# Attention matmuls grouped by key tile, with query spans of up to 384 columns

## The edit

The unit of work is no longer a pair of key tile and 128-query block but a key tile with all query blocks of the output bank that see it: 128 or 256 queries in branch A's first two patterns, 128 to 384 in branch B. The third pattern of branch A keeps its 128 queries. A group is filled with units in order of key tile as long as they fit into 512 columns. The bias strip lies so that the span reads one contiguous stretch of it. Each unit has its own multiply on VectorE; ScalarE still merges neighbouring units with equal numbers of keys. The value matmul adds a unit's span into the output bank, units of even key tile first.

```diff
-        def attention(pairs_by_otile, evac_fn, look=3, hook=None):
+        def attention(otiles, evac_fn, look=3, hook=None):
             groups = []
-                flat = [(bi, pi, p) for bi, blk in enumerate(ot["blocks"]) for pi, p in enumerate(blk)]
-                gsz = ot.get("gsz", 4)
-                chunks = [flat[i:i + gsz] for i in range(0, len(flat), gsz)]
+                cur, used = [], 0
+                chunks = []
+                for u_ in ot["units"]:
+                    if used + u_["N"] > 512:
+                        chunks.append(cur)
+                        cur, used = [], 0
+                    cur.append((u_, used))
+                    used += u_["N"]
+                if cur:
+                    chunks.append(cur)
...
             def stage1(gi):
-                for j, (bi, pi, p) in enumerate(ch):
-                        psb[bk][0:M, cols], lhsT=p["k"], rhs=p["q"], start=True, stop=True),
+                for j, (u_, c0) in enumerate(ch):
+                        psb[bk][0:M, c0:c0 + N], lhsT=u_["k"], rhs=u_["q"], start=True, stop=True),
...
-                while j0 < len(ch):
-                    j1 = j0 + 1
-                    while (j1 < len(ch) and ch[j1][2]["M"] == ch[j0][2]["M"]
-                           and ch[j1][2]["ecol"] == ch[j1 - 1][2]["ecol"] + 128):
-                        j1 += 1
...
-                        out=pTs[pslot][0:M, j0 * 128:j1 * 128], in0=pTs[pslot][0:M, j0 * 128:j1 * 128],
-                        in1=Ebuf[0:M, eh, ec:ec + (j1 - j0) * 128], op=ALU.mult),
+                for (u_, c0) in ch:
+                    M, N = u_["M"], u_["N"]
+                    S.op("dve", lambda e, pslot=pslot, u_=u_, M=M, N=N, c0=c0: e.tensor_tensor(
+                        out=pTs[pslot][0:M, c0:c0 + N], in0=pTs[pslot][0:M, c0:c0 + N],
+                        in1=Ebuf[0:M, u_["eh"], u_["ecol"]:u_["ecol"] + N], op=ALU.mult),
...
             def stage2(gi):
-                order = sorted(range(len(ch)), key=lambda j: (ch[j][1], ch[j][0]))
+                order = sorted(range(len(ch)), key=lambda j: (ch[j][0]["kt"] % 2, ch[j][0]["kt"]))
-                        psb[ob][:, bi * 128:(bi + 1) * 128], lhsT=p["v"], rhs=pTs[pslot][0:M, j * 128:(j + 1) * 128],
+                        psb[ob][:, u_["ocol"]:u_["ocol"] + N], lhsT=u_["v"], rhs=pTs[pslot][0:M, c0:c0 + N],
...
+                    def mkunit(pat, r, kt, blks, b0, qtok_fn, step):
+                        bmin = min(blks)
+                        N = 128 * len(blks)
...
                     for Q in range(4):
-                            blocks.append([mkpair(0, 0, b + 1, 128 * b, 1, "t1"), mkpair(0, 0, b, 128 * b, 1, "t0")])
+                        for kt in range(4 * Q, 4 * Q + 5):
+                            blks = [b for b in (kt - 1, kt) if 4 * Q <= b <= 4 * Q + 3]
+                            units.append(mkunit(0, 0, kt, blks, 4 * Q, lambda b: 128 * b, 1))
                     for r in range(4):
-                            blocks.append([mkpair(1, r, b + 1, r + 4 * 128 * b, 4, "t1"), mkpair(1, r, b, r + 4 * 128 * b, 4, "t0")])
+                        for kt in range(5):
+                            blks = [b for b in (kt - 1, kt) if 0 <= b <= 3]
+                            units.append(mkunit(1, r, kt, blks, 0, lambda b, r=r: r + 4 * 128 * b, 4))
...
                     for Q in range(4):
-                            for dj, shift in ((1, 0), (0, 128), (-1, 256)):
-                                kt = b + dj
+                        for kt in range(max(4 * Q - 1, 0), min(4 * Q + 4, 15) + 1):
+                            blks = [b for b in (kt - 1, kt, kt + 1) if 4 * Q <= b <= 4 * Q + 3]
+                            N = 128 * len(blks)
+                            shift = {kt - 1: 0, kt: 128, kt + 1: 256}[bmin]
```

More of the change, by code:

```diff
@@ L444, in qk_proj @@
                 qk_flush()
-        def attention(pairs_by_otile, evac_fn, look=3, hook=None):
+        def attention(otiles, evac_fn, look=3, hook=None):
             groups = []
-            for oi, ot in enumerate(pairs_by_otile):
-                flat = [(bi, pi, p) for bi, blk in enumerate(ot["blocks"]) for pi, p in enumerate(blk)]
-                gsz = ot.get("gsz", 4)
-                chunks = [flat[i:i + gsz] for i in range(0, len(flat), gsz)]
+            for oi, ot in enumerate(otiles):
+                cur, used = [], 0
[8 more added lines that the diff above has]
+                    chunks.append(cur)
                 for ci, ch in enumerate(chunks):
@@ L455, in attention @@
             obank = {}
-            mul_ctr = [0]
             def stage1(gi):
@@ L461, in stage1 @@
                 pslot = gi % 4
-                for j, (bi, pi, p) in enumerate(ch):
-                    M = p["M"]
-                    cols = slice(j * 128, (j + 1) * 128)
-                    S.op("pe", lambda e, bk=bk, p=p, M=M, cols=cols: e.matmul(
-                        psb[bk][0:M, cols], lhsT=p["k"], rhs=p["q"], start=True, stop=True),
-                        reads=p["reads"], writes=[("ps", bk)], inc=(j == len(ch) - 1))
+                for j, (u_, c0) in enumerate(ch):
+                    M, N = u_["M"], u_["N"]
+                    S.op("pe", lambda e, bk=bk, u_=u_, M=M, N=N, c0=c0: e.matmul(
+                        psb[bk][0:M, c0:c0 + N], lhsT=u_["k"], rhs=u_["q"], start=True, stop=True),
+                        reads=u_["reads"], writes=[("ps", bk)], inc=(j == len(ch) - 1))
                 j0 = 0
@@ L470, in stage1 @@
                     j1 = j0
-                    while j1 < len(ch) and ch[j1][2]["M"] == ch[j0][2]["M"]:
+                    while j1 < len(ch) and ch[j1][0]["M"] == ch[j0][0]["M"]:
                         j1 += 1
-                    M = ch[j0][2]["M"]
-                    S.op("act", lambda e, bk=bk, pslot=pslot, j0=j0, j1=j1, M=M: e.activation(
-                        out=pTs[pslot][0:M, j0 * 128:j1 * 128], in_=psb[bk][0:M, j0 * 128:j1 * 128], func=AF.Exp),
+                    M = ch[j0][0]["M"]
+                    ca = ch[j0][1]
+                    cb = ch[j1 - 1][1] + ch[j1 - 1][0]["N"]
+                    S.op("act", lambda e, bk=bk, pslot=pslot, ca=ca, cb=cb, M=M: e.activation(
+                        out=pTs[pslot][0:M, ca:cb], in_=psb[bk][0:M, ca:cb], func=AF.Exp),
                         reads=[("ps", bk)], writes=[("pT", pslot)])
                     j0 = j1
-                j0 = 0
-                while j0 < len(ch):
-                    j1 = j0 + 1
-                    while (j1 < len(ch) and ch[j1][2]["M"] == ch[j0][2]["M"]
-                           and ch[j1][2]["ecol"] == ch[j1 - 1][2]["ecol"] + 128):
-                        j1 += 1
[L484 to L489, removed]
-                        out=pTs[pslot][0:M, j0 * 128:j1 * 128], in0=pTs[pslot][0:M, j0 * 128:j1 * 128],
-                        in1=Ebuf[0:M, eh, ec:ec + (j1 - j0) * 128], op=ALU.mult),
+                for (u_, c0) in ch:
+                    M, N = u_["M"], u_["N"]
+                    S.op("dve", lambda e, pslot=pslot, u_=u_, M=M, N=N, c0=c0: e.tensor_tensor(
+                        out=pTs[pslot][0:M, c0:c0 + N], in0=pTs[pslot][0:M, c0:c0 + N],
+                        in1=Ebuf[0:M, u_["eh"], u_["ecol"]:u_["ecol"] + N], op=ALU.mult),
                         reads=[("pT", pslot), "Ebuf"], writes=[("pT", pslot)])
-                    j0 = j1
                 state[gi] = pslot
@@ L497, in stage2 @@
                 oi, ch, last = groups[gi]
-                ot = pairs_by_otile[oi]
+                ot = otiles[oi]
                 first_in_bank = oi not in obank
@@ L503, in stage2 @@
                 pslot = state[gi]
-                order = sorted(range(len(ch)), key=lambda j: (ch[j][1], ch[j][0]))
+                order = sorted(range(len(ch)), key=lambda j: (ch[j][0]["kt"] % 2, ch[j][0]["kt"]))
                 for oi_, j in enumerate(order):
[L506 to L509, removed]
-                        psb[ob][:, bi * 128:(bi + 1) * 128], lhsT=p["v"], rhs=pTs[pslot][0:M, j * 128:(j + 1) * 128],
-                        start=st, stop=(pi == nb - 1), skip_group_check=True),
-                        reads=[("pT", pslot)] + p["vreads"], writes=[("ps", ob)], inc=(oi_ == len(ch) - 1))
+                    u_, c0 = ch[j]
+                    M, N = u_["M"], u_["N"]
+                    S.op("pe", lambda e, ob=ob, u_=u_, M=M, N=N, c0=c0, pslot=pslot, st=(first_in_bank and oi_ == 0): e.matmul(
+                        psb[ob][:, u_["ocol"]:u_["ocol"] + N], lhsT=u_["v"], rhs=pTs[pslot][0:M, c0:c0 + N],
+                        start=st, stop=True, skip_group_check=True),
+                        reads=[("pT", pslot)] + u_["vreads"], writes=[("ps", ob)], inc=(oi_ == len(ch) - 1))
                 if last:
@@ L636, in build @@
                     drow = slice(64, 128) if u == 0 else slice(0, 64)
-                    def mkpair(pat, r, j, qtok0, step, kind):
-                        tok0, st, M, i0 = tiles[tidx[(pat, r, j)]]
```

(59 more changed lines are left out.)

## The program it belongs to

```python
def banded_attention(q, k, v, bias, half, blk, sink=None):
    # q: (N, L, Hq, hd); |key-query| <= half (half <= blk); keys of three neighbouring blocks
    s = einsum('nbqkgd,nbjkd->nbkgqj', qb, kw) * (hd ** -0.5) + bias
    s = where(|rel| <= half and key in range, s, NEG_INF)
    pr = exp(s - m); den = sum(pr) (+ exp(sink - m))
    o = einsum('nbkgqj,nbjkd->nbqkgd', pr / den, vw)

# branch A: 8 heads of 64; windows (128,1), (512,4), (2048,16): half = 64 at strides 1, 4, 16,
#           the three combined by their softmax denominators
# branch B: 8 query heads on 2 key/value heads, half = 128, with a learned sink per head
merged = sigmoid(ga) * (ya @ W_A) + sigmoid(gb) * (yb @ W_B);  x = x + merged @ W_out
# then SwiGLU and a gated per-layer embedding
```

## The kernel as it stood

| | before |
|---|---|
| time, two runs | 3085.03 and 3226.12 us (median 3155.58) |
| profiled execution: time / span of the slowest core | 3092.91 us / 3091.3 us |
| spans of the 8 cores | 3065.6 to 3091.3 us |
| mean granted TensorE clock of the cores | 0.833 to 0.838 |
| TensorE (PE) busy | 2713.9 us, 88% of the span, 14430 instructions |
| weight loads (PEld) busy | 1335.0 us, 43% |
| VectorE (DVE) busy | 1397.8 us, 45%, 2839 instructions |
| ScalarE (ACT) busy | 1046.3 us, 34%, 2148 instructions |
| share of the chain of waits | PE 70%, DVE 9%, DMA 7%, ACT 6%, issue 6% |

### One profiled run, no edit

One profiled execution on the slowest core, in us unless ns is written; L12 is line 12 of the kernel. 1 busy time (PEld: TensorE's weight loads), 2 busy tenths in 40 slices (PEclk: granted clock), 3 DMA queues, 4 the chain that ended last, 5 costly groups with the idle time before them and its releaser, 6 DMA issues.

```text
span 3091.3 us, 44058 instructions; the slowest of 8 cores (3065.6 to 3091.3 us)
## 1 busy us (share of the span) xinstructions
PE 2713.9 (88%) x14430; PEld 1335.0 (43%) x14608; DVE 1397.8 (45%) x2839; ACT 1046.3 (34%) x2148; POOL 209.4 (7%) x214
## 2 busy tenths in 40 slices
PE   4888898889896999999778898888999889999978
PEld 4444444454342444444334444445544334444434
DVE  1465566464436112112665566555544531221265
ACT  1445545684122110110345544567611211011033
POOL 0300000000002000000230000000000110000020
PEclk7657766858998999999787766776699999999989
DMA  4302001100301313212321200001020032322222
GB/s 114 35 9 15 8 1 15 20 10 1 46 10 26 53 20 56 38 20 29 62 29 14 15 1 8 15 1 29 1 41 14 15 48 37 42 33 39 29 62 110
DMA packets 120524, 90.27 MB, mean 29 GB/s; under 512 B 43599, under 2 KB 113615, under 8 KB 120304
## 3 DMA queue, kind: packets, MB, share of 16 engines
q0 software_dynamic: 111056, 66.30, 16.4%
q1 hardware_dynamic: 9248, 21.14, 2.0%
HBM read 145.34 MB, written 8.39 MB: 50 GB/s over the span
## 4 chain that ended last, share of the span: by engine, by line
PE 70%; DVE 9%; DMA 7%; ACT 6%; issue 6%; POOL 1%; DVEq 0%; SPq 0%; ACTq 0%; POOLq 0%
PE ps L117 57%; PE ps L114 14%; DVE R L114 4%; ACT scr L114 3%; DMA ring<-w_ffn_up 3%; DVE hT L114 2%; DVE pT L114 2%; ACT pT L114 1%; DMA ring<-w_out 1%; DMA R<-x 1%; ACT R L114 1%; DMA ring<-w_in 1%; POOL sq_all L114 1%; DVEq L91 0%; DMA ring<-w_ffn_gate 0%
## 5 line engine op out<-in xcount | busy, mean ns | idle before, releaser
L117 PE MATMUL ps<-hT,ring 128*128 128x512 bf16 x4655 | 1122.0, 385 | 85.6 <-DMA ring<-w_in 31.3
L117 PEld LDWEIGHTS ps<-hT,ring 128*128 128x128 bf16 x4760 | 471.2, 99 | 660.6 <-issue 121.8
L114 ACT ACTIVATE scr<-ps 128x512 f32<-128x512 f32 (+1 forms) x560 | 322.7, 593 | 1177.6 <-PE ps L114 1137.5
L117 PE MATMUL ps<-R,ring 128*128 128x512 bf16 x2064 | 519.6, 385 | 32.7 <-DMA ring<-w_out 27.8
L114 DVE TENSOR_TENSOR R<-ps,scr 128x512 bf16<-128x512 f32 (+1 forms) x240 | 157.5, 687 | 560.5 <-PE ps L114 497.0
L114 ACT ACTIVATE pT<-ps 128x512 bf16<-128x512 f32 (+4 forms) x832 | 300.7, 421 | 249.2 <-PE ps L114 156.6
L114 DVE TENSOR_TENSOR pT<-pT,Ebuf 128x128 bf16<-128x128 bf16 (+3 forms) x1296 | 320.6, 260 | 139.2 <-ACT pT L114 51.4
L117 PE MATMUL ps<-pT,R 128*128 128x128 bf16 (+1 forms) x1504 | 263.3, 288 | 82.7 <-DVE pT L114 81.1
L117 PEld LDWEIGHTS ps<-R,ring 128*128 128x128 bf16 x2112 | 208.8, 99 | 290.6 <-issue 51.8
L117 PE MATMUL ps<-R 64*128 64x128 bf16 x1504 | 291.4, 304 | 12.5 <-DVE R L114 11.5
L114 DVE TENSOR_TENSOR xT<-ps,xT 128x512 f32<-128x512 f32 x256 | 165.3, 686 | 278.3 <-PE ps L114 244.0
(11 more groups left out here) (65 smaller groups left out, 1646.0 us busy)
## 6 DMA issues: line engine op xcount, KB each, us to landing
ring<-w_ffn_down POOLq DMA_DIRECT2D x16, 704.0 KB, 7.2
R<-x SPq DMA_DIRECT2D x16, 512.0 KB, 7.9
ring<-w_in POOLq DMA_DIRECT2D x8, 1024.0 KB, 10.9
ring<-w_ffn_gate POOLq DMA_DIRECT2D x8, 1024.0 KB, 9.5
ring<-w_ffn_up POOLq DMA_DIRECT2D x8, 1024.0 KB, 8.4
y<-R SPq DMA_DIRECT2D x16, 512.0 KB, 2.7
ring<-w_in POOLq DMA_DIRECT2D x24, 256.0 KB, 8.5
ring<-w_out POOLq DMA_DIRECT2D x4, 1024.0 KB, 9.6
```

The costliest lines, as they stand in the source:

```text
L114: self.prog[eng].append(lambda e, c=call, s=s: getattr(e, c[0])(*c[1], **c[2]).then_inc(s, 1))
L117: self.prog[eng].append(lambda e, c=call: getattr(e, c[0])(*c[1], **c[2]))
```

## Forecast, written ahead of the run

The prediction took TensorE's columns at 1.2 GHz to bind in attention. Of 42 us for added group changes it kept 25 to 30, gave back 5 to 10: about +20 on some 3090 us, likeliest 3110, range 3065 to 3165.

## On the chip

Run time went up by 0.86%.

| | before | after |
|---|---|---|
| time, median | 3087.18 us (27 runs) | 3116.34 us (29 runs) |
| ratio | | 1.0086, 95% interval 1.0067 to 1.0105 |
| profiled execution: span of the slowest core | 3091.3 us | 3114.8 us |
| spans of the 8 cores | 3065.6 to 3091.3 us | 3092.0 to 3114.8 us |

The kernel became slower by 0.86%, which is 26.5 us on 3087. (In some runs the cores of one die are granted a lower clock; the times here and in the experiments are medians of all runs and the ratios are of the undisturbed ones, so the two differ by up to 0.3%, and the 3155.58 us shown ahead of the change is the median of one undisturbed and one disturbed run.)

The account below looks back on a forecast made before the run.

Parts of the forecast that it names:

- Merging columns gives TensorE nothing: Attention, both layers: at 1.2 GHz the columns bind and all 2016 x 128 stay, so fewer matmuls save TensorE nothing.
- Each change of group costs 0.11 us: Attention on TensorE: the new group's first weight load is exposed; 192 more groups, two changes each, 42 us at most.
- Part of the cost falls into waits that are there already, and a shallower look-ahead makes such waits longer: Attention: 82.7 us of waits before value matmuls absorb part; look-ahead covers a quarter fewer columns; 25 to 30 of 42 us remain.
- ScalarE and VectorE give back 5 to 10 us: Attention: 832 exponentials become 784, 1296 multiplies 1248, at 0.1 to 0.2 us fixed cost each; 5 to 10 us less.
- Longer matmuls keep attention at 2.4 GHz: Attention's way to a gain: a fifth of roughly 500 us column time at 2.4 GHz, about 3040 us; chance of faster 0.14.

## Looking back

### Why the prediction's total came close and its working was wrong

The change makes the kernel 0.86% slower (interval 0.67% to 1.05%), 3116.34 us against 3087.18. **The cause is branch B: its key-tile spans don't fill 512 columns, so a head takes 16 groups instead of 12, and its attention takes 125.3 us a layer instead of 107.3.** With the same spans reordered so that they fill the banks, branch B took 106.7 us and the kernel 0.9948 of the time before; with the old narrow pairs cut into 16 groups, branch B took 127.8 us and the kernel 1.0121 (1.0037 to 1.0206). Branch A gained 11.6 us in both layers together, against the 35.5 us that branch B lost.

- **The time.** 3110 us was forecast, as 20 us on some 3090; measured were 3116 and about +27. That it came so close is luck. The forecast priced 192 more groups, two changes each at 0.11 us, at 42 us, 28 of them in branch A and 14 in branch B, let 12 to 17 of them fall into waits, and gave 5 to 10 us back for ScalarE and VectorE. Branch A came out at -11.6 us and branch B at +35.5; the two errors cancel. (Set against the median of two runs shown with the kernel before, 3155.58 us, the same 3110 reads as a gain; the forecast did not reckon with that base.)
- **Merging columns gives TensorE nothing.** Right. The columns of branch B cost 76.4 us before and 75.7 after, at a granted clock of 0.51 and 0.52; with equal groups, wide against narrow was 106.7 against 107.3 us.
- **Each change of group costs 0.11 us.** This step failed. The net price is right, but it isn't paid by the group: it is paid where the weights of two consecutive matmuls differ in rows or columns (0.107 us from one 128-column matmul to the next where they don't, 0.22 to 0.25 where they do). In branch B the two counts go together (64 changes more, 8.2 us a layer; the forecast's rule gives 7), so it came out right there. In branch A they don't: it has 64 groups more in a layer and 174 shape changes fewer, because its 64-key tiles no longer stand between 128-key ones. So the 28 us of cost that the forecast had for branch A are not there. The kernel before showed this: from one group of scores to the next, with weights of the same shape, it took 0.11 us, no more than within a group. With the changed kernel's branch B issuing two groups of scores and then two of values (look-ahead 4, six `pT` buffers), the number of groups stayed, shape changes fell from 207 to 95 in a layer, and their cost from 26.7 to 11.1 us.
- **Part of the cost falls into waits that are there already, and a shallower look-ahead makes such waits longer.** Nothing of the cost fell into waits in branch B: the changes show in full, and the waits grew by 10.2 us a layer, more than the changes themselves. The cause given for longer waits was wrong as well. It is the order of issue: with four groups to an output bank, the work that finishes the third bank lands ahead of the head's last exponential, and TensorE waits about 1.4 us there, once a head. With that work alone moved behind the exponential, the waits fell from 27.4 to 16.7 us, against 17.2 in the kernel before, and branch B from 125.3 to 116.6 us.
- **ScalarE and VectorE give back 5 to 10 us.** The operations fell as counted, and so did the sum of their durations, by about 6 us for the exponentials (350 to 345 us, of both layers) and 8 for the multiplies (336 to 328); the fixed cost of 0.1 to 0.2 us each is right. But in branch B the exponentials became more, 96 to 128 in a layer, and ScalarE's busy time with them rose over the whole kernel from 300.7 to 316.9 us, because operations that follow one another closely overlap in the trace, and fewer of them do. No run shows that any of the saving reached the kernel's time.
- **Longer matmuls keep attention at 2.4 GHz.** That was the way to a gain, and it didn't happen; the granted clock of the stages moved by 0.01. The working has two slips: the columns of attention are 430 us at 1.2 GHz (2016 matmuls of 128 columns, twice), not some 500, and part of branch A ran at the higher level already. Its columns would take 136.5 us a layer at 1.2 GHz, and at the granted clock took 119.1 before and 122.1 after.

What stays open: in branch A 21 us a layer of shape changes went and 16 us of waits came. That is read from the distances in the trace; no run took branch A apart, and where its 6.6 us of gain a layer come from is not shown. In the kernel that issued two groups at a time, branch B's fall to 96.9 us was not divided between the fewer shape changes and the deeper look-ahead.

### What to carry to other kernels

When work is regrouped, count what each group pays beside its columns: changes of the weights' shape on TensorE, and the turns of banks and buffers that hang on the number of groups to an output. A merge that leaves groups at 384 of 512 columns can cost more than the instructions it saves, as here; reorder the units so that they fill the bank. And look at the timeline for two kinds of the same transition before pricing it: in the kernel before, the kind that cost nothing stood 3 us ahead of the kind that cost 0.13 us. A total that comes out close does not show that its terms were right; compare it stage by stage.

### What the runs showed of the hardware

- Going from 128-row weights to 64-row ones or back costs TensorE 0.11 to 0.14 us at 1.2 GHz (0.11 net of what comes back in the next distances), as much as 128 columns of work, though the weight load itself is hidden when the shape stays (0.107 us between matmuls, each with weights of its own). In the kernel before this took 18.5 of branch B's 107.3 us and 74.1 of branch A's 386.5 us, in one layer.
- Issuing two groups of scores and then two of values, with a deeper look-ahead, took branch B to 96.9 us a layer, 10.4 us less than in the kernel before. That kernel took 0.9903 of the time before; branch A's gain is in this number.
- Strided operands can cost as much: score matmuls of 128 queries and 128 keys that both lie 16 tokens apart took 0.24 us each at 1.2 GHz, with weights of equal shape, where neighbouring tokens take 0.107. Which of the two operands costs it is not shown.
- The releaser that a timeline names can be wrong where a matmul waits for a PSUM bank: with the output banks finished one group later, a wait of 1.09 us stood under a VectorE operation that doesn't read the bank, and the one that does had ended 0.26 us ahead of the matmul.
